# The two drives of each scan step on two row tiles of TensorE: one from copies moved by 32 partitions, with loops written out

### Which function is being tuned?

```python
bu_re = jnp.einsum('gpc,btgc->btgp', bb_re, uf)      # the drives, 32 channels (2 groups) -> 128 states per step
bu_im = jnp.einsum('gpc,btgc->btgp', bb_im, uf)
...
a_cum_re, a_cum_im, h_re, h_im = lax.associative_scan(_ssm_combine, elems, axis=1)
...
y = (jnp.einsum('btgp,gcp->btgc', h_re, c_re.astype(f32))
     - jnp.einsum('btgp,gcp->btgc', h_im, c_im.astype(f32))
     + d_skip.astype(f32) * uf)
```

### What does the change do?

The imaginary drive no longer reads the 32 partitions that the real drive reads. New buffers `u_next` and `B_next` hold the prompt's `u` and the imaginary half of `B`, moved by 32 partitions (the last 32 rows' successor wraps around), so that the two drives of a step use different 32-row tiles of the array. The copies are made by six DMAs at the start of the stage, two issued by SyncE ahead of its weight loads and four by ScalarE ahead of the eight activations that stage `D`. TensorE waits for `B_next` before the first drive, for the first tile of `u_next` there too, and for the rest of it before the first drive of the second iteration. The loops of SyncE and of ScalarE are written out.

```diff
@@ stage_scan
+        u_next = s.sb("u_next", [P, CT, NP])
+        B_next = s.sb("B_next", [P, CT, P])
+        u_in, B_in = s.sems("u_in", 2), s.sem("B_in")
+        turned_rows = ((slice(0, 96), slice(32, P)), (slice(96, P), slice(0, 32)))
@@ block.sync
-            with e.Fori(0, N1) as i:
+            for out, rows in turned_rows:
+                e.dma_start(u_next[out, 0, :], k.uT[rows, 0, 0:NP]).then_inc(u_in[0], 16)
+            for i in range(N1):
                 for u in range(PER1):
-                    w.load(e, i, PER1, u, columns(k.w_in, column1(i, u // U), UNIT * (u % U)))
+                    w.load(e, 0, 0, i * PER1 + u, columns(k.w_in, column1(i, u // U), UNIT * (u % U)))
@@ block.scalar
+            for out, rows in turned_rows:
+                e.dma_start(B_next[out], k.BT[rows, 1]).then_inc(B_in, 16)
+            for out, rows in turned_rows:
+                e.dma_start(u_next[out, 1:CT, :], k.uT[rows, 1:CT, 0:NP]).then_inc(u_in[1], 16)
             for t in range(CT):
                 e.activation(k.D[:, t, :], k.c("ident"), ACT.Copy, scale=k.ssm_d_col[:, t:t + 1]).then_inc(d_staged, 1)
...
-            body1(0, first=True)
-            with e.Fori(1, N1 - 1) as i:
-                body1(i)
-            body1(N1 - 1, last=True)
+            for i in range(N1):
+                body1(i, first=i == 0, last=i == N1 - 1)
@@ block.tensor
             def drive(i, q):
                 e.wait_ge(bu_free, i * 4 + (q + 1))
-                t, r = i + q // 4, slice(32 * (q % 4), 32 * (q % 4) + 32)
-                for c in range(2):
-                    mm = e.matmul(bu[q % 2][:, c, :], k.BT[r, c, t, :], k.uT[r, t, 0:NP], start=True, stop=True)
-                mm.then_inc(bu_ready, 1)
+                t, a, b = i + q // 4, 32 * (q % 4), 32 * ((q + 3) % 4)
+                if q % 4 == 0 and t < 2:
+                    e.wait_ge(u_in[t], 32)
+                e.matmul(bu[q % 2][:, 0, :], k.BT[a:a + 32, 0, t, :], k.uT[a:a + 32, t, 0:NP], start=True, stop=True)
+                e.matmul(bu[q % 2][:, 1, :], B_next[b:b + 32, t, :], u_next[b:b + 32, t, :], start=True,
+                         stop=True).then_inc(bu_ready, 1)
...
             e.wait_ge(d_staged, CT)
+            e.wait_ge(B_in, 32)
             drive(0, 0)
```

### What does the profiler show before the change?

How to read it: one execution, slowest core, us unless ns; L and a number is a source line. 1 busy time by engine, 2 the same in 40 slices (tenths; PEclk the granted TensorE clock), 3 DMA queues, 4 the chain that set the end, 5 groups by cost and what they waited for, 6 DMA issues and landing times. The chain is left out here.

```text
span 4599.7 us, 79619 instructions
## 1 busy us (share of the span) xinstructions
PE 4359.5 (95%) x29764; PEld 4161.5 (90%) x29764; DVE 2650.2 (58%) x4338; ACT 1541.5 (34%) x2344; POOL 2535.6 (55%) x1826
## 2 busy tenths in 40 slices
PE   7899997998998898999999999999799999999999
PEld 6788887887887897999999999999799999999899
DVE  4477765664333203779466676655566766767621
ACT  3122223454443323223333333333333333333232
POOL 5677862222223342445566776667566666666443
PEclk9999998999998998999999999999899999999899
DMA  4233332335975532234699999979788888878532
GB/s 112 72 92 95 92 94 87 111 109 199 351 267 172 167 112 78 90 99 139 221 333 320 345 333 335 331 265 325 295 334 318 344 330 321 337 283 341 198 100 94
DMA packets 365055, 993.56 MB, mean 216 GB/s; under 512 B 43922, under 2 KB 121490, under 8 KB 305970
## 3 DMA queue, kind: packets, MB, share of 16 engines
q1 hardware_dynamic: 268370, 554.21, 36.5%
q0 software_dynamic: 46560, 337.14, 18.9%
q10 hardware_dynamic: 49920, 99.47, 5.7%
HBM read 904.93 MB, written 85.72 MB: 215 GB/s over the span
## 5 line engine op out<-in xcount | busy, mean ns | idle before, releaser
L2769 PE MATMUL val_y_ps<-val_wt,val_v 128*128 128x384 f32 x6144 | 1074.0, 335 | 32.2 <-DVE val_wt L2843 23.9
L2769 PEld LDWEIGHTS val_y_ps<-val_wt,val_v 128*128 128x128 f32 x6144 | 1068.0, 188 | 37.6 <-issue 31.6
L248 PE MATMUL rt_acc<-xn_act,rt_w_hi 128*128 128x384 f32 x4096 | 1063.5, 340 | 31.0 <-POOL rt_w_rest L238 30.7
L238 POOL TENSOR_TENSOR rt_w_rest<-rt_w_raw,rt_w_hi 128x512 fp32r<-128x512 f32 x576 | 737.9, 1305 | 508.1 <-ACT rt_w_hi L233 505.8
L248 PEld LDWEIGHTS rt_acc<-xn_act,rt_w_hi 128*128 128x128 f32 x4096 | 739.8, 188 | 46.1 <-POOL rt_w_rest L238 42.6
L2731 POOL TENSOR_TENSOR val_v<-val_v_raw,val_v 128x2048 fp32r<-128x2048 f32 x128 | 591.3, 4619 | 328.5 <-ACT val_v L2802 328.4
L248 PE MATMUL rt_acc<-xn_act,rt_w_rest 128*128 128x384 f32 x2048 | 692.4, 338 | 0.0
L2646 DVE CUSTOM_DVE_ANT_0 rt_space<-rt_space,rt_mid 128x2048 f32<-128x2048 f32 x160 | 361.1, 2281 | 211.7 <-DMA rt_space<-in_peer_u,out_row_id 205.6
L2864 DVE TENSOR_TENSOR out_xT<-out_xT,val_y_ps 128x384 f32<-128x384 f32 x512 | 282.8, 552 | 340.6 <-PE val_y_ps L2769 340.6
L233 ACT ACTIVATE rt_w_hi<-rt_w_raw 128x512 fp32r<-128x512 f32 x576 | 334.9, 627 | 282.4 <-PE rt_acc L248 196.1
L248 PEld LDWEIGHTS rt_acc<-xn_act,rt_w_rest 128*128 128x128 f32 x2048 | 384.0, 187 | 0.0
(11 more groups left out here) (436 smaller groups left out, 7348.1 us busy)
## 6 DMA issues: line engine op xcount, KB each, us to landing
rt_w_raw<-in_peer_uT SPq DMA_DIRECT2D x512, 256.0 KB, 5.7
val_v_raw<-in_peer_vp SPq DMA_DIRECT2D x128, 1024.0 KB, 5.0
scan_w_raw<-in_w_in SPq DMA_DIRECT2D x128, 256.0 KB, 3.2
att_w_raw<-in_w_in SPq DMA_DIRECT2D x96, 256.0 KB, 3.3
hid_scratch<-rt_hid ACTq DMA_DIRECT2D x128, 192.0 KB
gate_scratch<-rt_space ACTq DMA_DIRECT2D x12, 2048.0 KB, 10.3
val_hid<-hid_scratch SPq DMA_DIRECT2D x32, 768.0 KB, 8.4
val_gate<-gate_scratch SPq DMA_DIRECT2D x32, 768.0 KB, 11.7
```

What stands on the lines that cost most here:

```text
L238: e.tensor_tensor(self.rest[:, s, 0:nk, :], self.raw[:, r, 0:nk, :], self.hi[:, s, 0:nk, :].bitcast(F32), ALU.subtract).then_inc(self.rest ...
L248: mm = e.matmul(acc[:, h, 0:width], w[:, s, k, :], act[:, kt0 + k, a, col + h * width:col + (h + 1) * width], start=first and k == 0 and w ...
L2769: mm = e.matmul(y_ps[:, t % 2, 0:DW], v[:, c % 2, a, j, t * P:(t + 1) * P], wt[:, g % 2, j, b, :], start=j == 0 and a == 0 and b == 0, sto ...
```

### How fast was the old version?

| what | value |
|---|---|
| time, median of 3 runs | 4592.54 us (4589.22 to 4593.18) |
| the profiled execution: its own time, its span | 4601.52 us, 4599.7 us |
| mean granted TensorE clock of it | 0.975 of full speed |
| TensorE matmuls busy, whole span | 4359.5 us (95%) |
| VectorE, ScalarE, GpSimd busy, whole span | 2650.2 us, 1541.5 us, 2535.6 us |
| 300 to 420 us, inside the scan: PE, DVE, ACT, POOL busy | 119.41, 88.00, 31.33, 94.48 of 120 us |
| first and last drive matmul of the scan start at | 169.3 us, 636.6 us |

### What was predicted before the run?

TensorE was taken to set the scan's pace: 27 us from overlapping drives plus 3 us from the loops, less 4 us for copies, about 26 us, less 2 us for the accumulator, gave 4568 us, range 4557 to 4584 us.

### Did it help?

The kernel needs nearly the same time, 0.44% less.

| | before | with the change |
|---|---|---|
| time, median, series 1 | 4592.86 us (6 runs) | 4571.88 us (4568.90 to 4578.15, 6 runs) |
| ratio, series 1 | | 0.9956, 95% interval 0.9944 to 0.9969 |
| time, median, series 2 | 4591.96 us (12 runs) | 4578.38 us (4574.12 to 4584.11, 6 runs) |
| ratio, series 2 | | 0.9967, 95% interval 0.9955 to 0.9980 |
| the profiled execution (series 1): own time, span | 4601.52 us, 4599.7 us | 4572.18 us, 4570.1 us |

The change makes the kernel 21.0 us faster in the first series and 13.6 us in the second. The stage's projection shortens by 27.3 us and begins 3.6 us later, so it ends 23.7 us earlier. Each trace is of one execution, and the one before is of a long one: 4601.52 us, 8.7 us above its median.

A forecast was written before the change was run, and what follows sets the result against it.

The forecast's parts named there:

- The overlap of the drives: In each scan step, four drive passes on two row tiles would overlap, 1.98 to about 1.13 us, 0.85 us less.
- TensorE sets the pace of the stage: In the scan, TensorE's matmuls are busy 119.41 of 120 us, so 0.85 us in each of 32 steps saves 27 us.
- The written-out loops: Writing out ScalarE's loop removes most of 16.9 us issue waits; TensorE waited only 3.1 us, so worth some 3 us.
- The room at the accumulator: Between ScalarE's copy and TensorE's next use: 1.7 us room, taken twice by a 0.85 us shorter drive; 2 us taken off.
- The copies: At the stage's start, four DMA issues ahead of staging D and weight loads sharing queues would cost an estimated 4 us.
- The sum: Whole kernel: about 26 us less, then 2 us taken off for the accumulator; 4568 us predicted.

### Why was the prediction right on the time, and where it was wrong?

**The overlap of the drives: right in kind and size.** The forecast took the attention's scores, two matmuls on two 64-row tiles in 1.13 us for four passes, as the pattern for the drives, which took 1.98 us for four on one tile. With the change they start 0.01 us apart and the next product follows after 1.06 us instead of 1.91 us, 0.85 us less in each step. With copies in the same place, on the same row tile, it is 1.91 us again and the kernel takes 4598.64 us. The Trainium skill, page "TensorE: Matmul & The Clock Gate", section "Part 3: Packing small matmuls — row/col tiling", says that matmuls on different row groups of the array run concurrently and start some 4 ns apart; the trace agrees as far as its rows go, which are rounded to 0.01 us.

**TensorE sets the pace of the stage: right, with a condition, and the size partly by luck.** 32 steps at 0.85 us were forecast as 27 us, and the stage's projection shortened from 490.7 to 463.4 us, by 27.3 us, but not step for step. From the first drive to the fourth the two traces take 41.77 and 41.68 us: VectorE, late at the start, eats that saving. The 28 steps behind give 28 x 0.85 = 23.8 us. A further 2.6 us are pauses and lower clock between steps, 5.5 us before and 3.0 us after, and 0.9 us come behind the last drive. That the total meets the 27 us is luck in part: the three first steps gave nothing, and the pauses of a long execution before (4601.52 us) made up for it.

**The written-out loops: the step that failed.** They were put at 3 us, added to the rest, since TensorE waited only 3.1 us for the accumulator. Alone they are worth 2.4 us of time (ratio 0.9995, interval 0.9985 to 1.0005). With the row tiles in place they are worth far more: row tiles with the loops kept reach only 4590.26 us, a ratio of 0.9985, and the whole change 0.9956 and 0.9967. The stage, from its first projection matmul to its last, is 483.1 us with the loops kept and 463.4 us without. The two parts do not add up: in the looped program the row tiles use up the room that hid ScalarE's delay.

**The room at the accumulator: seen, but not followed to its end.** The forecast found 1.7 us of room and said that a shorter drive takes it twice, so that it just fits, and took off 2 us. In the step that it read, the next projection matmul starts at 425.20 us, so the room is 1.8 us, and the divide takes 0.73 us; the median of the 24 divides in that trace is 1.37 us, so the room can be smaller. It just fits only where ScalarE is on time. In the looped program ScalarE loads a table of 1.28 us before the GELU in six iterations, and then issues four stores; after that GpSimd, VectorE and the copy of the accumulator are late in turn, and TensorE pauses, in one place for 0.84 us and 3.7 us later for 1.76 us. The second pause follows a divide of 1.83 us that runs beside a GpSimd instruction. From 333.7 to 340.5 us the granted clock was 0.50 (1.2 GHz), and the step with the second pause came out 4.46 us too long. With the loop of ScalarE written out, SyncE's kept, the stage is 463.5 us: it is ScalarE's loop alone. With the loads put back into the written-out program the stage is 472.2 us and the time 4585.39 us, a ratio of 0.9985 as with the loops kept: the loads are a cause, and what the loop adds to them is open. The forecast read the 16.9 us of ScalarE's issue waits as the loop's. With the change 5.3 and 9.1 us are left in two traces, but with the loop written out and the loads put back it is 13.7 us, so most of them are there without a loop.

**The copies: about as forecast.** They were put at 4 us. The projection starts 3.6 us later in the profile after, VectorE's first step 5.4 us later (186.9 against 181.5 us), and with copies that are not moved, so without row tiles, the kernel took 5.0 us more than with the written-out loops alone (an estimate, as the intervals of the two ratios overlap).

**The sum.** 4568 us were forecast. In a first series the time was 4571.88 us, 21.0 us under the kernel before; in a second one, on other runs of both kernels, the gain was 13.6 us, a little over half of the 24.5 us forecast. The stage ends 23.7 us earlier in the first trace and 23.1 us in the second (640.6 against 663.7 us), so the mechanism repeats; the trace before holds two stretches of lower clock that the written-out loops alone do not show, so its stage is rather long. The second trace loses 7.2 us behind the scan, from there to the first matmul into the routing's accumulator, against the trace before (640.6 to 1792.5 us, 663.7 to 1808.4 us). The first trace loses 2.8 us there (640.0 to 1787.5 us), and the second is of the longest execution of its series (4584.11 us), so much of the 7.2 us may be that execution's own; whether any of it belongs to the change was not settled. That the first series came so near the forecast is luck in part: by the forecast's own terms the row tiles alone were worth 27 - 4 - 2 = 21 us, and with the loops kept they were worth 5.7 us. The time came out because the change wrote the loops out as well, which the forecast put at only 3 us.

The main cause of the measured gain is that two drives on two row tiles overlap, 0.85 us in each step, and that ScalarE, without its loop and 11 table loads, is on time often enough for TensorE to make use of it: with the row tiles and the loops kept the gain is 5.7 us, with the loops written out and no row tiles 2.4 us, with both 13.6 and 21.0 us.

### What carries over to other kernels?

Two matmuls that each fill 32 rows and follow each other are worth placing on two row tiles, where the engine that runs them sets the pace; a copy moved by 32 partitions is enough (the results went to two banks, as before), and here it cost some 5 us once against 0.85 us in each step. Before a saving on the pacing engine is added up, follow the chain that frees its next buffer over two steps, and look for what another engine does only once in an iteration, such as a table load: it can be hidden at the old pace and not at the new one. Two parts of a change that are worth 2.4 and 5.7 us alone can be worth 13.6 to 21.0 us together, so parts are timed both with and without each other.

### What did the runs show of the hardware that was not expected?

A loop over an engine's program can cost more than its jump: ScalarE's loop over six iterations held 12 table loads of 1.28 us, the same iterations written out a single load. The Trainium skill, page "ScalarE: Activation LUTs", section "What ACT_TABLE_LOAD costs", gives 1.283 us for the load and 1.38 us for a drain beside it; the load agrees with these traces, and the drain does not show. In the looped program a copy ends at 304.40 us, the load runs from 304.42 to 305.70 us, and the GELU starts at 305.72 us; the measurement decides.

VectorE's divide, 128x544 out of and into SBUF, takes 0.72 to 1.86 us in the profile after. In one step (start us, us, engine, line):

```profile
271.16 1.26 POOL L238 TENSOR_TENSOR scan_w_rest<-scan_w_raw,scan_w_hi 128x512 fp32r<-128x512 f32 x1 [0.16 <-POOL scan_tw_tmp L751]
...
271.67 1.33 DVE L768 TENSOR_TENSOR scan_zout<-scan_zout,heads_rstd 128x544 f32<-128x544 f32 x1
...
272.38 1.75 POOL L753 TENSOR_TENSOR scan_tw<-scan_tw_tmp 128x512 f32<-128x512 f32 x1
...
274.20 0.77 PE L248 MATMUL scan_acc<-in_act,scan_w_hi 128*128 128x272 f32 x4 [1.03 <-ACTq L832]
```

The divide starts inside a GpSimd instruction and ends 0.58 us after it; the GpSimd instruction that follows takes 1.75 us instead of 1.28 us. The Trainium skill, page "SBUF — State Buffer", section "Terms", says that VectorE and GpSimd share a pair of ports that one of them holds for a whole instruction; these rows agree. In the eight traces of this case 63 divides take over 1 us, and every one ends 0.58 or 0.59 us after a GpSimd instruction that ran as it started. This too falls on the way to the accumulator, for which TensorE then waits 1.03 us: a pause that the change still has.
